# A diffusion backbone block on eight cores: output and query projections in plain fp32, even and odd contraction tiles in different halves of the output rows

**Profiler page.** How to read it: one execution, slowest core, us unless ns; L and a number is a source line. 1 busy time by engine, 2 the same in 40 slices (tenths; PEclk the granted TensorE clock), 3 DMA queues, 4 the chain that set the end, 5 groups by cost and what they waited for, 6 DMA issues and landing times. The chain is left out here.

```text
span 1552.4 us, 14884 instructions; the slowest of 8 cores (1532.9 to 1552.4 us)
## 1 busy us (share of the span) xinstructions
PE 1028.2 (66%) x4666; PEld 752.9 (48%) x4666; DVE 958.6 (62%) x1051; ACT 412.8 (27%) x479; POOL 562.6 (36%) x309
## 2 busy tenths in 40 slices
PE   2678898989989899798889998889780000000004
PEld 0244487767768778687678876664340000000000
DVE  4586757276845333665544522745679988677786
ACT  5555441333321325334331212343420000000001
POOL 3435404333423233121200002700056768677650
PEclk9689999999999999899999997989895555555555
DMA  9877666699875673565555655589989999999994
GB/s 286 262 237 220 205 217 201 200 283 311 280 248 202 228 232 113 197 187 177 182 198 171 217 195 167 189 289 338 328 258 339 343 333 340 335 341 338 337 337 174
DMA packets 91446, 389.51 MB, mean 251 GB/s; under 512 B 9480, under 2 KB 28744, under 8 KB 55976
## 3 DMA queue, kind: packets, MB, share of 16 engines
q1 hardware_dynamic: 53864, 211.82, 41.5%
q0 software_dynamic: 18432, 134.23, 25.4%
q10 hardware_dynamic: 19072, 42.51, 8.3%
HBM read 369.61 MB, written 18.92 MB: 250 GB/s over the span
## 5 line engine op out<-in xcount | busy, mean ns | idle before, releaser
L1708 PE MATMUL p_rows<-x_own,twice_identity 64*64 64x512 f32 x8 | 7.8, 1080 | 356.4 <-DVE h L1864 356.4
L418 POOL TENSOR_TENSOR light_parts<-arena,light_parts 128x1024 fp32r<-128x1024 f32 x48 | 127.3, 2652 | 281.2 <-ACT light_parts L480 281.2
L1565 POOL DMA_INDIRECT ring<-in_u,expert x64 | 122.1, 1907 | 170.8 <-DVE expert L1813 134.4
L1708 PEld LDWEIGHTS p_rows<-x_own,twice_identity 64*64 64x64 f32 x8 | 1.1, 202 | 361.9 <-issue 361.9
L612 DVE SCALAR_TENSOR_TENSOR arena<-arena,c_act 128x512 f32<-128x512 f32 x135 | 151.1, 1119 | 17.4 <-DMA arena<-in_w_ada 4.1
L1565 POOL DMA_INDIRECT ring<-in_v,expert x64 | 139.0, 2172 | 58.4 <-DVE mod_gate L1864 23.8
L154 PE MATMUL p_proj_bank<-h_hi,win_hi 128*128 128x512 f32 x384 | 157.7, 411 | 0.9 <-PEq L302 0.7
L1820 DVE SCALAR_TENSOR_TENSOR mod_scale<-ring,h 128x2048 f32<-128x2048 f32 x64 | 146.7, 2292 | 18.6 <-DMA ring<-in_u,expert 12.8
L155 PE MATMUL p_proj_bank<-h_lo,win_hi 128*128 128x512 f32 x384 | 153.9, 401 | 0.0
L171 PE MATMUL p_proj_bank<-win_hi,h_hi 128*128 128x512 f32 x384 | 153.2, 399 | 0.0
L156 PE MATMUL p_proj_bank<-h_hi,win_lo 128*128 128x512 f32 x384 | 152.3, 397 | 0.0
(11 more groups left out here) (286 smaller groups left out, 2170.6 us busy)
## 6 DMA issues: line engine op xcount, KB each, us to landing
arena<-in_w_ada SPq DMA_DIRECT2D x52, 1024.0 KB, 7.7
win_stage<-in_w_in SPq DMA_DIRECT2D x38, 1024.0 KB, 9.4
mod_half<-in_w_ada SPq DMA_DIRECT2D x56, 512.0 KB, 4.7
arena<-in_w_in ACTq DMA_DIRECT2D x48, 512.0 KB, 7.0
win_stage<-in_w_ada SPq DMA_DIRECT2D x16, 1024.0 KB, 7.5
ring<-in_w_out SPq DMA_DIRECT2D x16, 1024.0 KB, 11.2
ring<-in_w_query SPq DMA_DIRECT2D x16, 1024.0 KB, 21.0
x_all<-in_x SPq DMA_DIRECT2D x4, 1024.0 KB, 19.4
```

The costliest lines, as they stand in the source:

```text
L418: nc.gpsimd.tensor_tensor(l_lo, light[:, l % LIGHT_STAGES], l_hi.bitcast(F32), ALU.subtract).then_inc(z["l_lo"], 1)
L1565: nc.gpsimd.indirect_dma_start(ring[row_place(n)][:], None, dram[table], bass.IndirectOffsetOnAxis(expert[:, pick:pick + 1], 0)).then_inc( ...
```

**Starting point.**

| | before |
|---|---|
| median of 3 runs (range) | 1558.54 us (1553.93 to 1560.72) |
| profiled execution, span of its slowest core | 1552.4 us |
| spans of the eight cores | 1532.9 to 1552.4 us |
| TensorE matmul busy | 1028.2 us (66%), 4666 instructions |
| VectorE busy | 958.6 us (62%) |
| ScalarE busy | 412.8 us (27%) |
| GpSimd busy | 562.6 us (36%) |
| moved by DMA | 389.51 MB, mean 251 GB/s |

**Computes.**

```python
h = rmsnorm(x, norm1_g) * (1 + sc1) + sh1                  # sh1 .. g2: silu(c) @ w_ada + b_ada
parts = split(h @ w_in, IN_SPLITS)                         # 8 parts of 1024; the same for the context
hg_lat = hgrn2_mixer(...)                                  # recurrence in both directions, 8 heads
da_lat = diff_attention(...)                               # differential attention, 8 heads
x = x + g1 * (concatenate([hg_lat, da_lat], -1) @ w_out)   # output projection, 2048 x 2048
h2 = rmsnorm(x, norm2_g) * (1 + sc2) + sh2
q = (h2 @ w_query).reshape(p, 8, 2, 128)                   # query projection, 2048 x 2048
s = einsum('phjd,hjnd->phjn', q, sub_keys)
sv, si = top_k(s, 16)
best, ci = top_k(sv[:, :, 0, :, None] + sv[:, :, 1, None, :], 16)   # over 256 sums
idx = i1 * 128 + i2                                        # 128 experts of 16384 for each token
act = gelu(einsum('pd,phkd->phk', h2, u[idx]))
x = x + g2 * einsum('phk,phkd->pd', softmax(best) * act, v[idx])
return rmsnorm(x, final_norm_g)
```

**Patch.** All 32 units are multiplied in plain fp32 straight from the ring, with 64 stationary columns. Contraction tiles with an even number go into output rows 0 to 63, odd ones into rows 64 to 127. The splits of the weights (17 on ScalarE, 17 on VectorE), of the mixers' output and of `h2`, with their buffers and waits, are gone. The copy that adds the halves is as it was. The core of the diff:

```diff
-SPLIT_UNITS = [n for n in range(UNITS) if ring_unit(n)[2] in (0, 3) or ring_unit(n) == ("w_query", 0, 1)]
...
-    def high(self, act, m):
-        n = SPLIT_UNITS[m]
-        act.wait_ge(self.ring_in[n % RING], 16 * (n // RING) + 16)
-        if m >= 2:
-            act.wait_ge(self.used, SPLIT_UNITS[m - 2] + 1)
-        self.nc.scalar.activation(self.hi[m % 2][:], self.ring[n % RING][:], ACT.Copy).then_inc(self.hi_made, 1)
-
-    def low(self, dve, m):
-        n = SPLIT_UNITS[m]
-        dve.wait_ge(self.hi_made, m + 1)
-        self.nc.vector.tensor_tensor(self.lo[n % RING][:], self.ring[n % RING][:], self.hi[m % 2][:].bitcast(F32), ALU.subtract).then_inc(self.lo_made, 1)
...
-            def unit(n, parts, whole):
+            def unit(n, whole):
 
                 _, g, u = ring_unit(n)
-                if n in SPLIT_UNITS:
-                    pe.wait_ge(weights.lo_made, split(n) + 1)
-                else:
-                    landed(pe, n)
+                landed(pe, n)
                 for t in range(4):
-                    kt, w = 4 * u + t, slice(t * 512, (t + 1) * 512)
-                    if n in SPLIT_UNITS:
-                        mm(A[:, cols(g)], parts[:, kt], weights.hi[split(n) % 2][:, w], start=kt == 0, stop=False)
-                        last = mm(A[:, cols(g)], parts[:, kt], weights.lo[slot(n)][:, w], start=False, stop=kt == KT - 1)
-                    else:
-                        last = mm(A[0:OWN, cols(g)], whole[:, kt], ring[slot(n)][:, w], start=False, stop=False)
+                    kt, side = 4 * u + t, slice(t % 2 * OWN, t % 2 * OWN + OWN)
+                    last = mm(A[side, cols(g)], whole[:, kt], ring[slot(n)][:, t * 512:(t + 1) * 512], start=kt < 2, stop=kt >= KT - 2)
                 last.then_inc(used, 1)
...
-            v.tensor_tensor(k.mix_whole[:, 0:HEADS], heads_of(rtmp), gate[:], ALU.mult).then_inc(z["mix"], 1)
-            dve.wait_ge(z["mix_hi"], 1)
-            v.tensor_tensor(k.mix[:, 0:HEADS, OWN:2 * OWN], k.mix_whole[:, 0:HEADS], k.mix[:, 0:HEADS, 0:OWN].bitcast(F32), ALU.subtract).then_inc(z["mix_lo"], 1)
+            v.tensor_tensor(k.mix[:, 0:HEADS], heads_of(rtmp), gate[:], ALU.mult).then_inc(z["mix"], 1)
...
-                a(h2t[:, tiles, 0:OWN], turned, ACT.Copy).then_inc(z["h2_hi"], 1)
-                a(h2_whole[:, tiles], turned, ACT.Copy).then_inc(z["h2_whole"], 1)
-            weights.high(act, 10)
+                a(h2t[:, tiles], turned, ACT.Copy).then_inc(z["h2t"], 1)
...
-            weights.low(dve, 2 * G + 3)
-            weights.low(dve, 2 * G + 4)
             retrieve(0)
-            weights.low(dve, 2 * G + 5)
-            weights.low(dve, 2 * G + 6)
-            dots(0, 2)
-            weights.low(dve, 2 * G + 7)
-            dots(2, 2)
-            weights.low(dve, 2 * G + 8)
-            dots(4, 1)
-
+            dots(0, 5)
             retrieve(1)
```

More of the change, by code:

```diff
@@ L1072, in mixers @@
                  "cos rot rtmp kr s mx nb e inv w pt ptr pv "
-                 "gap diag x ex ab lv sc qie qia qi o sq ss ln rs mul mix mix_hi mix_lo")
+                 "gap diag x ex ab lv sc qie qia qi o sq ss ln rs mul mix")
         z = {n: sem("p3_" + n) for n in names.split()}
@@ L1187, in _ @@
                 if h == HEADS - 1:
-                    act.wait_ge(z["lv"], LEVELS + 1)
-                    act.wait_ge(z["kr"], HEADS)
-                    k.weights.high(act, 0)
                     act.wait_ge(z["o"], 1)
@@ L1203, in _ @@
             a(flat(diag), flat(diag), ACT.Exp, scale=-0.5).then_inc(z["rs"], 1)
-            act.wait_ge(z["mix"], 1)
-            a(k.mix[:, 0:HEADS, 0:OWN], k.mix_whole[:, 0:HEADS], ACT.Copy).then_inc(z["mix_hi"], 1)
         @block.vector
@@ L1301, in _ @@
                     last.then_inc(z["qi"], 1)
-            k.weights.low(dve, 0)
             dve.wait_ge(z["kr"], HEADS)
@@ L1484, in output_and_experts @@
         keys, qt = take(HJ, 2 * NKEYS), take(G, 2, 2, OWN)
-        h2t, h2_whole, products, q_sb, y, g2, fg = k.mix, k.mix_whole, sc2, g1, (g1, h2), sh2, n2g
+        h2t, products, q_sb, y, g2, fg = k.mix, sc2, g1, (g1, h2), sh2, n2g
         s_sb, cand = sb("key_scores", [P, HJ, NKEYS]), sb("pair_scores", [P, HALF_HEADS, TOPK * TOPK])
@@ L1504, in output_and_experts @@
         att_heads = slice(HEADS, 2 * HEADS)
-        names = ("att_sq att_ss att_ln att_rs att_mul att_mix att_hi att_lo twice_in o both h2_hi h2_whole h2_lo g1_in x_in shift_in last_in gain_in keys_in tmp x1 gain ss ssum ln rstd hn h ht q qtp qt sc ev turn "
+        names = ("used att_sq att_ss att_ln att_rs att_mul att_mix twice_in o both h2t g1_in x_in shift_in last_in gain_in keys_in tmp x1 gain ss ssum ln rstd hn h ht q qtp qt sc ev turn "
                  "found sif cand ab abf gd ge gs gi g eq pick red if idx "
@@ L1522, in output_and_experts @@
         gathered = lambda n: nc.vector.wait_ge(s_r[row_place(n)], 16 * len(earlier(n)) + 16)
-        weights, used = k.weights, k.weights.used
-        split = lambda n: SPLIT_UNITS.index(n)
+        used = z["used"]
         complete = lambda g: 2 * G + 2 * g + 2
@@ L1576, in _ @@
             a(att_sq, attended, ACT.Square).then_inc(z["att_sq"], 1)
-            weights.high(act, 1)
             act.wait_ge(z["att_ss"], 1)
@@ L1581, in _ @@
             a(att_rs, att_rs, ACT.Exp, scale=-0.5).then_inc(z["att_rs"], 1)
[L1582 to L1586, removed]
             for g in range(G):
-                weights.high(act, 5 + g)
                 act.wait_ge(used, complete(g))
@@ L1598, in _ @@
             a(rstd[:], rstd[:], ACT.Exp, scale=-0.5).then_inc(z["rstd"], 1)
-            weights.high(act, 9)
             for half in range(2):
@@ L1612, in _ @@
             for g in range(G):
-                if g + 1 < G:
-                    weights.high(act, 2 * (G + g) + 3)
                 act.wait_ge(used, 4 * (G + g) + 4)
                 a(q_sb[:, cols(g)], A[:, cols(g)], ACT.Copy).then_inc(z["q"], 1)
-                if g + 1 < G:
-                    weights.high(act, 2 * (G + g) + 4)
                 act.wait_ge(z["qtp"], g + 1)
@@ L1666, in _ @@
             for n in range(2 * G):
-                unit(n, k.mix, k.mix_whole)
+                unit(n, k.mix)
                 if n == 0:
@@ L1671, in _ @@
             pe.wait_ge(z["att_mix"], 1)
-            pe.wait_ge(z["att_lo"], 1)
             for g in range(G):
                 for n in (2 * G + 2 * g, 2 * G + 2 * g + 1):
-                    unit(n, k.mix, k.mix_whole)
+                    unit(n, k.mix)
                 if g:
@@ L1683, in _ @@
                 last.then_inc(z["ht"], 1)
-            pe.wait_ge(z["h2_whole"], 2)
-            pe.wait_ge(z["h2_lo"], 2)
+            pe.wait_ge(z["h2t"], 2)
             for g in range(G):
                 for n in range(4 * (G + g), 4 * (G + g) + 4):
-                    unit(n, h2t, h2_whole)
+                    unit(n, h2t)
                 pe.wait_ge(z["q"], g + 1)
@@ L1724, in residual @@
                 v.tensor_tensor(h2[:, cols(g)], x[:, cols(g)], sc2[:, cols(g)], ALU.mult).then_inc(z["hn"], 1)
-            weights.low(dve, 1)
             dve.wait_ge(z["att_rs"], 1)
@@ L1729, in _ @@
             dve.wait_ge(z["att_mul"], 1)
-            v.tensor_tensor(k.mix_whole[:, att_heads], heads_of(att), k.da_gain[:].rearrange("p (h o) -> p h o", o=1).to_broadcast([P, HEADS, OWN]),
+            v.tensor_tensor(k.mix[:, att_heads], heads_of(att), k.da_gain[:].rearrange("p (h o) -> p h o", o=1).to_broadcast([P, HEADS, OWN]),
                             ALU.mult).then_inc(z["att_mix"], 1)
[L1732 to L1736, removed]
             dve.wait_ge(z["gain_in"], 32)
@@ L1740, in _ @@
             for g in range(G):
-                weights.low(dve, 5 + g)
                 if g == 1:
@@ L1754, in _ @@
                 v.scalar_tensor_tensor(h2[:, cols(g)], h2[:, cols(g)], rstd[:], sh2[:, cols(g)], ALU.mult, ALU.add).then_inc(z["h"], 1)
[L1756 to L1762, removed]
             def top16(before, n, src, val, idx):
@@ L1925, in program @@
         k.arena = ctx.enter_context(nc.sbuf_tensor("arena", [P, ARENA], F32, side="right"))
-        arena_place = nc.sbuf_top
         k.states, k.mixer = StateInputs(nc, k), MixerInputs(nc, k)
@@ L1941, in program @@
         k.clear_passing(nc)
-        k.mix, k.mix_whole = sb("mix_parts", [P, KT, 2 * OWN], F32R), sb("mix", [P, KT, OWN])
-        ring_place = nc.sbuf_base
+        k.mix = sb("mix", [P, KT, OWN])
         k.ring = [sb(f"ring{s}", [P, UNIT]) for s in range(RING)]
         k.ring_in = [k.semaphore(nc, f"ring_in{s}") for s in range(RING)]
-        k.weights = SplitWeights(nc, k, arena_place, ring_place)
         k.psum_a, k.psum_b = (ctx.enter_context(nc.psum_tensor(f"p_{n}", [P, 2048], F32)) for n in ("rows", "turned"))
```

**Outcome.** Run time went down by 0.56%.

| | before | changed |
|---|---|---|
| median of 20 runs (range) | 1557.38 us (1549.45 to 1615.79) | 1547.28 us (1541.97 to 1593.10) |
| ratio, 95% interval | 1 | 0.9944 (0.9926 to 0.9962) |
| spans of the eight cores, profiled execution | 1532.9 to 1552.4 us | 1522.2 to 1550.0 us |
| TensorE matmul busy | 1028.2 us | 1010.8 us |
| VectorE busy | 958.6 us | 910.5 us |

The kernel is faster by 0.56%, with an interval of 0.38 to 0.74%; of 1557 us that is 8.7 us. The medians lie 10.1 us apart.

The account below looks back on a forecast made before the run. Where the change acts, transfers were taken to bound the kernel: 10 to 11 us from the hole and about 1 us from the mixers' end, 1558.5 - 11 = 1547 us, range 1541 to 1566.

Parts of the forecast that it names:

- Neighbours in different halves overlap, 1.8 us a unit: Projection units on TensorE: neighbouring plain fp32 matmuls writing different output halves overlap, about 1.8 us against 2.06 split, 3.6 plain.
- Transfers bound it, so the hole closes and no more: Between weight loads and expert gathers: about 11 us with almost nothing moving closes; bytes and 390 us of gathers stay.
- an overlap of only 1.4x: Matmuls of the two projections: even this weaker overlap of the two halves would give the same time, 1547 us.
- The hole's size: Stretch with almost nothing moving before the first gather's data, about 11 us; closing it was to gain 10 to 11 us.
- The mixers' end: End of the mixers, ahead of the output projection: the split of the mix (1.5 us) falls away, gaining about 1 us.
- when the gathers start: Last four output weights land near 1069 us, first query group takes 7 us, gathers start near 1107 us, before loads end.
- The strongest way to the other side: Both projections: halves do not overlap, 3.6 us a unit, first gather later, about 1567 us; slower by over 0.5% given 0.16.

**Why the prediction was right, and where a term was off.**

**The main cause is shown.** The gain comes from fp32 matmuls in different halves of the output rows that overlap, so that the first expert gather is issued before the weight loads have run out, and the DMA engines, which set the time of this part, lose about 8 us less to idling in it. The forecast was 1547 us, the measurement 1547.28 us (ratio 0.9944, 0.9926 to 0.9962). With all tiles in one half and the splits removed all the same, the kernel took 1574.6 us beside 1557.5 us of the kernel before on that chip, and the first gather came 105 us after the first projection matmul (92 before, 76 in the changed kernel): with the overlap gone, the gain is gone and turns into a loss. That the forecast time was met within 0.3 us is in part luck: the terms that the traces confirm add up to 8.1 us and not to 11, as worked out below, and the ratio gives 8.7.

**"Neighbours in different halves overlap, 1.8 us a unit": right.** A unit is four plain fp32 matmuls of 64 stationary columns by 512, two records each in the trace. Four units took 7.09 us in the changed kernel, two units with all tiles in one half 7.0 us, a factor of 1.98 for two column halves at a granted clock of 1.0 (the 2.4 GHz level). The Trainium skill, "TensorE: Matmul & The Clock Gate", Part 3 (Measured speedup vs the span model), gives 2.38 for three column tiles of 32; two tiles of 64 came closer to their number here. My picture of the overlap was too narrow, though. I took it that only records next to each other overlap; with the tiles in the order 0, 2, 1, 3, four records in a row in one half, the unit still took 1.8 us. With eight records in a row in one half a pair of units took 5.4 us: for the first 1.8 us four records ran alone, and only then did the other half begin. The same part of that page of the Trainium skill (The mechanism) says that matmuls start and end in program order. With starts in that order four records in a row would hold the other half back for three of them, about 2.7 us a unit; the 1.8 us measured decide against it for these streams, and what the starts show is a look ahead of about four records.

**"Transfers bound it, so the hole closes and no more": right.** From the first projection matmul to the end of the gathers the cores took a mean of 485.0 us before and 478.3 after. DMA idle time in it, from the DMA shares of the eight cores, fell from 2.5% of 485.0 (about 12 us) to 0.9% of 478.3 (about 4 us); with all tiles in one half it rose to 5.25% of 495.4 (about 26 us). Three more runs bear on it. Half of the projections' matmuls left out: 476.5 us. Halves changed only from unit to unit, first gather 5 us later: 478.3 us. 4.2 MB of loads added that nothing waits for: 490.2 us. So where the first gather comes 72, 76, 77 or 81 us after the first projection matmul, the stretch is 476.5 to 478.3 us; where it comes at 92 or 105 us, it is 485.0 or 495.4 us. The forecast also said that an overlap of only 1.4x would give the same time. What was tried is the run with halves changed from unit to unit: a query group took 8.97 us in it, an overlap of 1.6x against 4 x 3.54 us in one half, and the gain stayed. 1.4x itself was not tried.

**The hole's size: over, 10 to 11 us forecast, 6.6 us found.** I read the hole on the slowest core, core 7, and took it whole for the kernel. By core the stretch fell by 4.5 to 9.4 us (core 7 from 487.9 to 478.4), a mean of 6.6. Two things make the difference. The DMA engines' idle time between 68 and 110 us behind the first projection matmul, which is the hole, was about 6.5 to 10.5 us by core, a mean of 8, and core 7 had the largest. And the engines were busy 1 to 2 us longer with the same transfers: idle time fell by about 8 us, the stretch by 6.6. On core 6 the 15 us in which gathers and weights run side by side moved 317 GB/s in place of 338 to 341, which is 1 us; in the 15 us behind the first gather the other cores moved 314 to 358 GB/s, so that slowing is not shown as a rule.

**The mixers' end: 1 us forecast, 1.5 us found.** From the end of the last exponential of the mixers' norm to the first projection matmul core 7 took 3.6 us before, and core 6 took 2.1 us after: one ScalarE and one VectorE pass of 0.6 to 0.7 us, which split the mixers' output, are gone. With the 6.6 us this makes 8.1 us, inside the interval of 5.9 to 11.5 us that the ratio gives. The rest of the 10.1 us between the medians of the 20 executions is not resolved: the cores start this stage anywhere between 1011 and 1047 us of their spans in all these runs, by what happens in the stages ahead, which the change hardly touches.

**The step that was mis-sized, without harm: when the gathers start.** I put the last output weights 33 us and the first gather 71 us behind the first projection matmul (near 1069 and 1107 us). On core 6 the last output unit started 37.2 us behind it, and the first gather came at 73.9 to 77.8 us by core. The weights landed later; probably because the first units ran below full clock (0.63 in the first 4.4 us, 0.87 in the next 15.5) and gave their buffers back late, and because the last loads queue behind 6 MB of modulation rows, gains, the core's own rows and keys. No run separates the two. The first query group took 8.8 us and not 7: from 1091.5 to 1095.0 us the granted clock was 0.50 (the 1.2 GHz level), after 10.5 us in which TensorE was busy for 2.9, and then 1.0. The kernel before had the same there, 11.4 us for its first group and not the 9.8 that I had taken, so the saving of 2.6 us is near the forecast 2.8; the norm chain lost 1.5 us where I had 1.4. The sum did not hang on it, as a first gather at 81 us still left no hole in the run with halves changed from unit to unit, and the loads end some 86 us behind the first projection matmul (1036 to 1122 us before).

**The strongest way to the other side: right in kind, sized low.** For two halves that do not overlap I had 1567 us against 1558.5, 8.5 us slower. With all tiles in one half the stretch grew by 10.4 us over the kernel before, and the time by 17 us between the medians (ratio 1.0119, 1.0020 to 1.0219). What I had left out is that slow units also hold back the ring's own loads: a DMA share of 0.84 over the 87 us of the projections on the slowest core. What lies between the 10.4 and the 17 us is not resolved.

**What to carry to other kernels.**

Where transfers bound a stage, look for the holes in them and ask which engine's lateness makes each: a faster engine is worth the hole and then nothing (here halving TensorE's work once more brought under 2 us). Alternate contraction tiles of a 64-column stationary operand between output rows 0 to 63 and 64 to 127: that made plain fp32 cheaper than the two-pass split (1.8 against 2.06 us a unit), without 17 passes on ScalarE and 17 on VectorE over the weights. The two halves must be added afterwards; the matmul with the stacked identities that does it, 1.0 us for 512 columns, was there already. Where cores drift by 20 us in earlier stages, measure from event to event on each core; this told 7 us apart where the times of one kernel lay more than 10 us apart from run to run.

**What had not been expected of the hardware.**

- Two column halves overlapped fully (factor 1.98) although the matmuls of both read all 128 rows of different moving tiles, in fp32.
- The overlap did not need neighbours: with the tiles in the order 0, 2, 1, 3 four units ran in 7.14 us, as fast as in the order 0, 1, 2, 3 with 7.09.
- It did not reach far either: with eight records in a row in one half, the other half stood empty for the first four of them (1.8 us), and the block of four units took 8.97 us.
